# Hyena and gate projections as seven products, keys last, the short convolution between them, and the second norm threaded into the output projection

**Profiler page.** How to read it: one execution, slowest core, us unless ns; L and a number is a source line. 1 busy time by engine, 2 the same in 40 slices (tenths; PEclk the granted TensorE clock), 3 DMA queues, 4 the chain that set the end, 5 groups by cost and what they waited for, 6 DMA issues and landing times.

```text
span 3745.8 us, 53242 instructions
## 1 busy us (share of the span) xinstructions
PE 3522.1 (94%) x22152; PEld 2777.2 (74%) x22152; DVE 1830.9 (49%) x4260; ACT 801.1 (21%) x1875; POOL 316.0 (8%) x502
## 2 busy tenths in 40 slices
PE   6999999788979999999989999999997999999996
PEld 2344455677449999999965545888844999999996
DVE  6641422797245444433423565888725544433442
ACT  2121100121121111111121004666512111111112
POOL 0110000021100000000000000111101000000001
PEclk9999999989979999999999999999998999999998
DMA  9931031222327888888750112000122688888875
GB/s 362 335 126 45 23 122 61 100 83 103 127 101 248 276 283 293 276 291 297 273 188 23 45 45 62 18 18 18 62 85 104 223 282 293 277 290 295 281 273 205
DMA packets 281778, 647.15 MB, mean 173 GB/s; under 512 B 9421, under 2 KB 9825, under 8 KB 279874
## 3 DMA queue, kind: packets, MB, share of 16 engines
q1 hardware_dynamic: 244546, 508.14, 37.4%
q0 software_dynamic: 36992, 135.60, 11.9%
HBM read 580.39 MB, written 57.02 MB: 170 GB/s over the span
## 4 chain that ended last, share of the span: by engine, by line
PE 83%; DVE 10%; DMA 3%; ACT 2%; issue 2%; SPq 1%; POOL 0%; DVEq 0%; ACTq 0%; POOLq 0%
PE ps L1334 27%; PE ps L1360 13%; PE ps L972 8%; PE ps L1206 7%; PE ps L937 6%; PE ps L934 5%; PE ps L1450 3%; PE ps L1497 3%; PE ps L1464 2%; PE ps L903 1%; DMA ring<-in_w_mod 1%; PE ps L982 1%; PE ps L1365 1%; ACT hT L1862 1%; DVE hT L2564 1%
## 5 line engine op out<-in xcount | busy, mean ns | idle before, releaser
L1334 PE MATMUL ps<-big,ring 128*128 128x144 f32 x8192 | 1032.3, 288 | 4.2 <-DVE big L2456 4.2
L1334 PEld LDWEIGHTS ps<-big,ring 128*128 128x128 f32 x8192 | 1015.2, 191 | 13.2 <-issue 11.8
L1360 PE MATMUL ps<-big,ring 128*128 128x144 f32 x4096 | 512.0, 286 | 0.0
L1360 PEld LDWEIGHTS ps<-big,ring 128*128 128x128 f32 x4096 | 505.6, 190 | 0.0
L2484 DVE TENSOR_TENSOR big<-big,ps 128x144 f32<-128x144 f32 x256 | 77.9, 304 | 503.2 <-ACT big L1794 499.5
L1794 ACT ACTIVATE big<-ps 128x144 f32<-128x144 f32 x256 | 74.5, 291 | 979.8 <-PE ps L1334 979.8
L1206 PE MATMUL ps<-ring,yT 128*128 128x512 f32 x576 | 253.0, 601 | 7.8 <-DVE yT L2338 3.5
L937 PE MATMUL ps<-ring,hT 128*128 128x512 f32 x576 | 251.9, 593 | 0.9 <-ACT big L1647 0.9
L2456 DVE TENSOR_SCALAR big<-ps,amul,modc 128x128 f32<-128x128 f32 x256 | 84.5, 403 | 319.0 <-PE ps L1287 318.9
L1206 PEld LDWEIGHTS ps<-ring,yT 128*128 128x128 f32 x576 | 110.4, 193 | 146.0 <-issue 137.2
L937 PEld LDWEIGHTS ps<-ring,hT 128*128 128x128 f32 x576 | 107.9, 191 | 129.0 <-issue 128.9
(11 more groups left out here) (424 smaller groups left out, 4260.4 us busy)
## 6 DMA issues: line engine op xcount, KB each, us to landing
ring<-in_moe_wg SPq DMA_DIRECT2D x64, 2048.0 KB, 10.7
ring<-in_moe_wu SPq DMA_DIRECT2D x64, 2048.0 KB, 13.3
ring<-in_moe_wd SPq DMA_DIRECT2D x64, 2048.0 KB, 11.1
ring<-in_w_mod SPq DMA_DIRECT2D x24, 2048.0 KB, 19.4
big<-aff_t POOLq DMA_DIRECT2D x30, 512.0 KB, 4.0
ring<-in_w_in_even SPq DMA_DIRECT2D x7, 2048.0 KB, 7.8
ring<-in_w_in_odd SPq DMA_DIRECT2D x6, 2048.0 KB, 7.7
big<-x_res POOLq DMA_DIRECT2D x24, 512.0 KB, 8.0
```

The costliest lines, as they stand in the source:

```text
L1334: last_mm = mm(ps[:, 3 + f % 2, g * CAP:(g + 1) * CAP], w[u - n0][:, k, c * P:(c + 1) * P], xsT[b][:, k, :], start=k == 0, stop=k == DK - 1)
L1360: last_mm = mm(ps[:, 3 + d % 2, 0:CAP], w[4 + d // 4][:, k, (d % 4) * P:(d % 4 + 1) * P], hid[:, k, :], start=k == 0, stop=k == DK - 1)
```

**Starting point.**

| what | value |
|---|---|
| time, median of 3 runs | 3751.53 us (3746.92 to 3753.88) |
| the profiled execution: its time, its span | 3747.63 us, 3745.8 us |
| busy share of the span | TensorE (PE) 94%, VectorE (DVE) 49%, ScalarE (ACT) 21%, GpSimd (POOL) 8% |
| granted TensorE clock, mean over the span | 0.971 |
| 450 to 650 us (most of Hyena's columns) | PE busy 200.0 of 200 us, DVE 52.8, granted clock 1.00 |
| 640 to 677.6 us | PE busy 27.0 of 37.6 us, granted clock 0.92 |
| 1052.1 to 1069.1 us (second norm, layer 0) | PE busy 9.5 of 17.0 us, granted clock 0.85 |
| 1069.1 to 1075.8 us (router's logits, layer 0) | PE busy 6.6 of 6.7 us, granted clock 0.61 |
| 72 transpositions of the second norm, layer 0 | PE busy 9.5 us |
| one channel tile of the short convolution on DVE | 4.05 us from first to last instruction |
| store of one convolved channel tile, issue to landing | 3.1 us median, 4.8 at most |

**Computes.**

```python
def even_mixer(h, s0, w_in, ...):
    proj = h @ w_in                                   # 1024 -> 3584 columns
    hy_in, q, k, v, g = jnp.split(proj, [1536, 2048, 2560, 3072], axis=-1)
    y_hy = hyena(hy_in, ...)                          # short_conv3 first
    q, k, v = heads(q), heads(k) * (RET_HEAD_DIM ** -0.5), heads(v)
    o_f, s_f = retention_chunked(q, k, v, log_g[0], s0[:, 0])
    o_b, s_b = retention_chunked(q[:, ::-1], k[:, ::-1], v[:, ::-1], log_g[1], s0[:, 1])
    o = head_group_norm(o_f + o_b[:, ::-1])
    y_ret = jax.nn.silu(g) * o.reshape(B, L, RET_W)
    return jnp.concatenate([y_hy, y_ret], axis=-1) @ w_out, ...

def short_conv3(x, w, b):
    xp = jnp.pad(x, ((0, 0), (1, 1), (0, 0)))
    return xp[:, :-2] * w[0] + xp[:, 1:-1] * w[1] + xp[:, 2:] * w[2] + b

# every layer, after the mixer:
x = x + g1 * y
h = rms_norm(x, norm2_g[l]) * (1.0 + sc2) + sh2
aff = jax.nn.softmax(h @ w_router, axis=-1)           # then the expert mixture
```

**Patch.** The Strassen scheme takes six blocks in place of two: gate, queries, Hyena's three, keys, in this order; only the values stay plain. The gate block is computed with the token tiles as weights ("N"), the others as before ("T"). The gate's sums are passed through SiLU in place afterwards. The convolution of a block's four channel tiles stands behind the last two adds of that block, two tiles behind each. The backward start state is loaded early into a buffer of its own. In both layers the second norm's transpositions and the logits stand behind single parts of the output projection, and the router's weights get a buffer of their own and an earlier load.

```diff
-        even_units = w_units(a["w_in_even"][0], [2560, 3072])
+        even_units = w_units(a["w_in_even"][0], [2560])
         held = {"p.": [unit(None), unit(None)]}
-        even_units += w_units(a["w_in_even"][0], [1536, 2048])
-        held["p."] += [unit(None), unit(None)]
-        even_units += w_units(a["w_in_even"][0], [0, 512, 1024])
+        for cols in ((3072, 1536), (0, 512), (1024, 2048)):
+            if cols[0] != 3072:
+                held["p."] += [unit(None), unit(None)]
+            even_units += w_units(a["w_in_even"][0], cols)
...
+        second_norm_groups = ((0, 1, 2), (3, 4, 5), (6, 7), (8,))
+        turn_behind = {8: 0, 9: 1, 10: 2, 14: 3, 15: 4, 16: 5}
+        turn_bank = (4, 4, 4, 4, 4, 4, 2, 4, 0)
...
-        even_jobs = ([(even_units[g], "N", t) for t in sum(at_first, ()) for g in range(2)]
-                     + [(even_units[2], "T", c) for c in range(4)] + [(even_units[3], "T", c) for c in range(4)]
-                     + [(even_units[4 + c // 4], "T", c % 4) for c in range(12)])
+        even_jobs = [(even_units[0], "N", t) for t in sum(at_first, ())]
...
-        split = {"p.": dict(first=0, plain=18, units=even_units[2:4], out=(qT, kT), scale=(1.0, float(P) ** -0.5),
+        split = {"p.": dict(first=0, plain=T, units=even_units[1:], kind="NTTTTT", scale=(1.0,) * 5 + (float(P) ** -0.5,),
+                            out=([gtok], [qT[:, 0:2], qT[:, 2:4]], conv_in, conv_in, conv_in, [kT[:, 0:2], kT[:, 2:4]]),
...
+            def gates_open():
+
+                act.wait_ge(*at("t.acc", 5))
+                for t in range(0, 8, 2):
+                    A(gtok[:, t:t + 2, :], gtok[:, t:t + 2, :], ACT.Silu)
...
+            def second_norm_behind(l, j):
+
+                if j == 8:
+                    pe.wait_ge(*at(f"o{l}.gev", 4))
+                if j in turn_behind:
+                    turn_tile(f"n2{l}.", turn_behind[j])
+                if j == 11:
+                    logits(l, 0, 6)
...
                     out_part(l, j, range(DK) if j >= 4 else (range(4), (AH - 1,))[l], j >= 4, True)
+                    second_norm_behind(l, j)
+                pe.wait_ge(*at(p + "x", 2 * T - 2))
+                turn_tile(f"n2{l}.", 6)
+                turn_tile(f"n2{l}.", 7)
+                logits(l, 1, 7)
                 pe.wait_ge(*at(p + "mm", 2 * T))
...
                 pe.wait_ge(*at(p + "x", 2 * T))
-                pe.wait_ge(*at(p + "gev", 4))
+                turn_tile(f"n2{l}.", 8)
+                pe.wait_ge(*at(f"e{l}.lpart", 1))
+                logits(l, 2, 6)
...
             norm("n10.", 0, 0, at_first, early=True)
-            split_sums("p.", "n10.", 0, lambda i: None)
+            nothing = lambda i: None
+            split_sums("p.", "n10.", 0, nothing)
+            split_sums("p.", "n10.", 1, nothing)
             decays()
-            split_sums("p.", "n10.", 1, lambda i: None)
-            short_conv()
+            for u in range(2, 5):
+                c = 4 * (u - 2)
+                split_sums("p.", "n10.", u, lambda i: short_conv(range(c + 2 * i - 8, c + 2 * i - 6)) if i >= 4 else None)
+            split_sums("p.", "n10.", 5, nothing)
             retention()
```

More of the change, by code:

```diff
@@ L127, in build @@
                 "m.big_free": 1,
-                "e.tab": 64, "e.lg": 4, "e.lpart": 3, "e.sub": 1, "e.exp": 1, "e.aff": 1, "e.at": 3, "e.affT": 3,
+                "e.tab": 48, "c.small": 16, "e.lg": 4, "e.lpart": 3, "e.sub": 1, "e.exp": 1, "e.aff": 1, "e.at": 3, "e.affT": 3,
                 "e.aft_out": 16, "e.bc0": 7 * 16, "e.bc1": 8 * 16, "e.oh": NE, "e.ranked": NE, "e.ix": NE,
@@ L133, in build @@
                 "e.to": NE, "e.rows": NE, "e.added": 16 * NE, "e.scattered": NE}
-        N_SPLIT = 6
-        carried = {"e.cast": ("e.pe_ctx", 0), "e.cb": ("e.pe_ctx", 1), "e.cx": ("e.pe_ctx", 5), "e.c0": ("e.pe_ctx", 10),
+        N_SPLIT = 10
+        carried = {"e.rw": ("c.small", 16 * 12), "e.cast": ("e.pe_ctx", 0), "e.cb": ("e.pe_ctx", 1), "e.cx": ("e.pe_ctx", 5), "e.c0": ("e.pe_ctx", 10),
                    "e.c1": ("e.pe_ctx", 11), "e.cm": ("e.pe_ctx", 13),
@@ L154, in common @@
             base, off = carried.get(name, (name, 0))
-            return base, off + (k * adds[base] if k else 0), name
+            each = adds[base] if k else 0
+            return base, off + (each[k] if isinstance(each, tuple) else k * each), name
         def s(name):
@@ L421, in build @@
         odd_sum = va[:, 2:6, 512:1024]
-        split = {"p.": dict(first=0, plain=18, units=even_units[2:4], out=(qT, kT), scale=(1.0, float(P) ** -0.5),
+        conv_in = [v.rearrange("p (c t) -> p c t", c=2) for v in (yT[:, 0:2304], yT[:, 5632:7936])]
+        split = {"p.": dict(first=0, plain=T, units=even_units[1:], kind="NTTTTT", scale=(1.0,) * 5 + (float(P) ** -0.5,),
+                            out=([gtok], [qT[:, 0:2], qT[:, 2:4]], conv_in, conv_in, conv_in, [kT[:, 0:2], kT[:, 2:4]]),
                             last_sum=[yT[:, 4608:5632], yT[:, 7936:8960]]),
-                 "q.": dict(first=2, plain=T, units=odd_units[1:5], scale=(0.125, 0.125, 1.0, 1.0),
-                            out=(qTa[:, 0:4], qTa[:, 4:8], kTa[:, 0:4], kTa[:, 4:8]),
+                 "q.": dict(first=6, plain=T, units=odd_units[1:5], kind="TTTT", scale=(0.125, 0.125, 1.0, 1.0),
+                            out=[[x[:, c:c + 2], x[:, c + 2:c + 4]] for x in (qTa, kTa) for c in (0, 4)],
                             last_sum=[odd_sum[:, 0:2, :], odd_sum[:, 2:4, :]])}
@@ L436, in corner, with summand, split_mm, split_ev @@
         def corner(p, u, o, t):
-            return split[p]["out"][u][:, 2 * o:2 * o + 2, 512 * t:512 * t + 512]
+            to = split[p]["out"][u]
+            if split[p]["kind"][u] == "N":
+                return to[0][:, 4 * t:4 * t + 4, 256 * o:256 * o + 256]
+            return to[o][:, :, 512 * t:512 * t + 512]
         def pair(p, g):
-            return 6 if g == 7 * len(split[p]["units"]) - 1 else 2 * (g % 3)
+            return 6 if p == "q." and g == 7 * len(split[p]["units"]) - 1 else 2 * (g % 3)
+        def summand(p, u, i):
+            b = pair(p, 7 * u + i)
+            if split[p]["kind"][u] == "N":
+                return ps[:, b:b + 2, :].rearrange("p b (t n) -> p (b t) n", t=2)
+            return ps[:, b:b + 2, :]
+        def split_mm(p):
+            return split[p]["plain"] + 8 * len(split[p]["units"])
+        def split_ev(p):
+            return split[p]["plain"] + 3 * len(split[p]["units"])
         def mm_of(p, j):
@@ L613, in _ @@
                 pool.wait_ge(*at(f"p.u_out{b}", 16 * 6))
[L615 to L619, removed]
+            pool.wait_ge(*at("p.ev", split_ev("p.")))
+            pool.wait_ge(*at("p.mm", split_mm("p.")))
+            ld(sfwd.rearrange("p (h n) -> p h n", h=RH), a["state_ret"][0, 0, 0].rearrange("h p n -> p h n"), "r.s0")
             pool.wait_ge(*at("r.st", 9))
@@ L671, in after_mixer @@
                     load_x(a["x_sample"][0], a["x_prompt"][0])
+                if l:
+                    pool.wait_ge(*at("e0.lg", 4))
+                ld(rw.rearrange("p (k e) -> p k e", k=DK),
+                   a["moe_router"][l].rearrange("(k p) e -> p k e", p=P), f"e{l}.rw")
                 for tiles in by_three:
@@ L906, in _, with turn_tile, logits @@
             mod_cols(len(mod_units) - 1)
[L908 to L921, removed]
+            def turn_tile(p, j):
+                pe.wait_ge(*at(p + "xn", j + 1))
+                if j:
+                    pe.wait_ge(*at(p + "evA", j if j < 6 else 6))
+                    pe.wait_ge(*at(p + "evD", j if j < 6 else 6))
+                for c in range(DK):
+                    i = tr(ps[:, turn_bank[j] + c // 4, (c % 4) * P:(c % 4 + 1) * P],
+                           XN[:, j, c * P:(c + 1) * P], ident[:, :])
+                    if c % 4 == 3:
+                        i.then_inc(s(p + ("tA", "tD")[c // 4]), 1)
+            def logits(l, j, bk):
+                p, m = f"n2{l}.", f"e{l}."
+                pe.wait_ge(*at(m + "rw", 16))
+                pe.wait_ge(*at(p + "evA", 3 * j + 3))
+                pe.wait_ge(*at(p + "evD", 3 * j + 3))
+                for k in range(DK):
+                    g, wide = k % 4, 32 if k < 4 else NE
+                    i = mm(ps[32 * g:32 * g + wide, bk, 0:384], rw[:, NE * k:NE * k + wide],
+                           hTv[:, k, 384 * j:384 * (j + 1)], start=k < 4, stop=k >= 4, tile_position=(0, 32 * g))
+                i.then_inc(s(m + "lg"), 1)
             def job(p, jobs, j):
@@ L969, in product @@
                     w = quadrant(n, o, d)
-                    for c in range(2):
+                    for c in range(2 if sp_["kind"][u] == "T" else 4):
                         for k in range(4):
-                            ins = mm(ps[:, pair(p, g) + c, :], w[:, k, c * P:(c + 1) * P], moving[k],
-                                     start=k == 0, stop=k == 3)
+                            if sp_["kind"][u] == "T":
```

(141 more changed lines are left out.)

39 lines of the change are left out of this document (17 added, 22 removed).

**Predicted.** The prediction took TensorE, 100% busy through layer 0's projections, as the bound there; gains of 26 + 20 + 9 = 55 us gave 3697 us, with 3680 to 3722 us in 8 of 10 cases.

**Effect.** The edit saved 1.2% of the run time.

The changed kernel took 3705.61 us (median of 4 runs, 3701.20 to 3710.12), against 3749.84 us for the kernel before beside it (4 runs): 44.2 us less, a ratio of 0.988 with a 95% interval of 0.9868 to 0.9893. The profiled execution took 3701.2 us, its span is 3699.4 us, 46.4 less than before. The busy share of TensorE is 94% in both pages, so the shares say nothing of where the time came from.

What follows compares the result with a forecast made beforehand.

Steps and rivals of the forecast that it cites:

- fewer products: Layer 0 projections: seven products for eight in Hyena's three blocks and the gate's, 28 us less 2 for small context matmuls: 26.
- the way into retention: Last projection product to first retention step: 31 us before, 10 us with keys last, put at 20 us less.
- the second norm: Behind the output projections: tail 24 us to about 12, about 7 moved into TensorE's stream; 5 us in each layer, put at 9.
- 6 us would be left: Hyena's blocks: convolutions take 16 us of VectorE per 56 us unit, leaving 6 us before the next unit's third product needs sums.
- The way to a slower kernel: Convolutions, stores, sums 20 us late at three units, output projections stalled 10 us each: about 3777 us; slower had chance 0.04.

**Why the prediction was right in the whole and wrong in one term.**

Forecast were 3697 us and 55 us of gain, from three terms: 26 for fewer products, 20 for the way into retention, 9 for the second norm. Measured were 3705.6 us and 44.2. The profiles give 25.8, 10.0 and 8.0 us (for the norm, 11.0 + 9.5 saved behind the two output projections, 5.6 + 6.9 added in them): 43.8 us of the 46.4 between the two profiles, and nearly all of the rest is scatter ahead of the change. No errors cancelled: the gain came out 10.8 us short, and one term was 10 us too large. Two small sums in the forecast are off by one: 31 less 10 was put at 20, and 5 us in each of two layers at 9.

- **The main cause of the gain is the fewer products.** TensorE is busy through the projections but for 1.0 us before and 2.4 after, so a product that is not computed comes off the time. The projections went from 431.2 to 405.4 us. With one product of each of the four new blocks computed twice, and all else left, they took 432.7 us again and the kernel 3731.3, 17.4 below the kernel before: 26.8 of the 44.2 us were gone. The term stood at 26 and measured 25.8.
- **The term for the way into retention was twice too large; this is the step that failed.** The prediction read from the chain of waits that TensorE's last product ended at 646.4 us, 31 us before retention. That row was the channel tile before the last. TensorE ran on, fully busy, until 661.8, and the true gap was 16.7 us. A chain that goes through an engine that works in order can enter at a piece of work that was not the last to arrive: GpSimd stored the last but one tile and then stood 15.0 us, a stretch that the chain calls "issue", time without a wait that the profile shows, while the last tile was still being multiplied. The table of the profile before held the sign: from 640 us on TensorE was busy for 27.0 us, where products up to 646.4 and the 36 key transpositions (5.2 us) make 11.6. After the change the gap is 6.7 us, where 10 had been estimated; the term is 10.0 in place of 20, and the missing 10 us are nearly the whole difference between 55 and 44.2. How the 10.0 divide is not shown: 5.3 us of the old gap were the wait for the start states behind the last store, the change both put the keys last and loaded the backward state early, and no run loaded it late again.
- **Keys last are worth more than the gap before shows, once Hyena is split.** A split block finishes its four channel tiles together, so with the keys before Hyena two convolutions follow the last add, and their stores run beside four 2 MB loads: the gap was 28.2 us and the kernel 25.1 us below the kernel before in place of 44.2. With those loads held back the stores took 3.1 us in place of up to 11.7, and the gap was 16.1. So splitting Hyena without moving the keys would have lost 11.5 us at this step (28.2 in place of 16.7), although the backward start state was loaded early in that run; with the order the step wins 10.0. The prediction did not see this.
- **The convolution does stay hidden.** The forecast put the convolution of a finished block between the adds of VectorE and estimated that 6 us would be left before TensorE needs the next block's weight sums; 6.8 us were left, and TensorE's idle time in the split blocks is 0.0. The way to a slower kernel that the prediction named, sums that come 20 us late in each of three blocks and output projections stalled by 10 us each, did not come about.
- **The second norm was sized about right, and is small for the reason given, that the threaded work lengthens the projection:** the tail of layer 0 went from 24 to 11.7 us (estimated 12), and the two projections grew by 5.6 and 6.9 (estimated 7). With the norm in its own stage again the kernel took 3708.9 us, 39.8 below the kernel before; the traces of the two give 6.0 us, the medians 4.4, with overlapping ranges. Its size is known to a few microseconds only.

The busy share of TensorE, 94% before and after, said nothing of any of this. The Trainium skill, Trainium Kernel Development and Optimization, Performance Expectations, calls matmul busy time a bad measure of how near a kernel is to its limit; the two pages here agree, with 46.4 us between their spans and the same 94%.

**What to carry to other kernels.**

A scheme that does fewer products paid in full here, where the matmul engine hardly paused, and one product computed twice is a cheap test of that. Before a row of the chain of waits is taken as the end of a stage, look whether the engine went on working behind it: here a stretch of 15.0 us without a cause on an in-order engine was the sign. When blocks of work become larger, put one whose results nobody post-processes last, and look at which loads start at the moment the blocks' buffers come free.

**What the runs showed of the hardware.**

Four stores of 576 KB from the queue of GpSimd took 9.9 us in the median and up to 11.7 while four loads of 2 MB from the queue of SyncE ran, and 3.1 us each when these loads waited. The Trainium skill, DMA: Bandwidth & Descriptors, Issuing engines are not separate DMA queues, says that transfers started by different engines run on the same 16 DMA engines and interleave; the runs here agree.

After a pause TensorE ran at a lower clock for a while, and here that cost little. Over the first 6 us of retention's state products the granted clock was 1.00 after the 6.7 us in which TensorE kept transposing keys, 0.65 after the 28.2 us gap and 0.59 after the 16.1 us gap:

```profile
640.00:646.00 6.00, 4.35 (x32) 1.00 1.02 421
```
```profile
663.50:669.50 6.00, 5.28 (x26) 0.65 0.16 45
```
```profile
650.50:656.50 6.00, 5.51 (x25) 0.59 0.97 365
```

The columns are the length, TensorE's busy time and records, the granted clock, the DMA share and GB/s, for the changed kernel, for the changed kernel with the keys before Hyena, and for that one with the four loads held until the stores had landed. The clock is a mean over the 6 us: in steps of 1.5 us it was 0.50 (1.2 GHz) up to 666.5 us with the keys before Hyena and up to 655.0 with the loads held, and 1.00 (2.4 GHz) from 668.0 and 656.5 on. At the end of the stage little is seen of it: from the first to the last state product it is 45.5, 46.4 and 51.7 us, and the last holds 5.4 us in which VectorE waits for a store.
